# A router computed from the transposed x1 with pre-scaled weights, shift rows stored ahead, and gates multiplied out of PSUM

### Which function is being tuned?

```python
def rms_norm(x, g):
    xf = x.astype(jnp.float32)
    y = xf * lax.rsqrt(jnp.mean(jnp.square(xf), axis=-1, keepdims=True) + EPS)
    return (y * g.astype(jnp.float32)).astype(x.dtype)
...
def merge_branches(oa, ob, ga, gb, p):
    mix = jax.nn.sigmoid(ga) * (oa @ p['w_proj_a']) + jax.nn.sigmoid(gb) * (ob @ p['w_proj_b'])
    return mix @ p['w_out']
...
def hierarchical_moe(h, p):
    ...
    lg = (t @ p['w_router_group'] + p['b_router_group']).astype(jnp.float32)
    g_sel = jnp.argmax(lg, axis=-1)
    g_w = jax.nn.softmax(lg, axis=-1)[ar, g_sel][:, None]
    le = (t @ p['w_router_expert'] + p['b_router_expert']).astype(jnp.float32)
    le_sel = le.reshape(n_tok, N_GROUPS, EXPERTS_PER_GROUP)[ar, g_sel]
    top_v, top_i = lax.top_k(le_sel, TOP_K)
    w_pair = g_w * jax.nn.softmax(top_v, axis=-1)
    e_id = g_sel[:, None] * EXPERTS_PER_GROUP + top_i
    y = routed_experts(t, e_id, w_pair, p['w_e1'], p['w_e3'], p['w_e2'])
    return y.reshape(b, s, d)

def channel_sublayer(x, sh, sc, gt, p):
    h = rms_norm(x, p['g_pre_ffn']) * (1 + sc) + sh
    return x + gt * rms_norm(hierarchical_moe(h, p), p['g_post_ffn'])

def context_layer(x, mod, p, lambda_init):          # latent_layer is alike, with rotary and the context's keys
    sh1, sc1, g1, sh2, sc2, g2 = mod
    h = rms_norm(x, p['g_pre_mix']) * (1 + sc1) + sh1
    ...
    x = x + g1 * rms_norm(merge_branches(oa, ob, ga, gb, p), p['g_post_mix'])
    x = channel_sublayer(x, sh2, sc2, g2, p)
    return x, (ka, va, kb, vb)
```

### Which lines change?

Five things change together. The gate multiply of VectorE reads the product from PSUM, and ScalarE no longer copies it, so TensorE writes a bank again only when the multiply has read it. The router's weights are multiplied once by the scale of the second modulation (two versions, for context and latent tokens); TensorE transposes x1 itself, and the logits are multiplied by the token's reciprocal norm and get a row that holds shift times weights plus bias. The router's eight products over k go alternately to two groups of 64 output partitions, and a product with `fold_r` adds the two groups and transposes them back. The shift rows are stored to h2's place in HBM ahead of time, and GpSimd adds the scaled rows there with accumulating transfers. The order of the row work changes a little, and VectorE copies the second half of the columns of the last two tiles.

The diff; renames and declarations of names are cut.

```diff
...
@@ -254,8 +254,8 @@
         weights_ring = at("weights_ring", 2 * HL * UNIT, offset=base + RAW_MIX * UNIT * 4)
         rows_ring_base = pt_base - 10 * UNIT * 4
         rows_ring = at("rows_ring", 10 * UNIT, offset=rows_ring_base)
-        h2T_v = [h2T[:, :], pt[:, 0:D]]
-        rlT = orow[0:NR, 0:2 * P]
+        x1T_v = [x1T[:, :], pt[:, 0:D]]
+        rlT = orow[:, 0:2 * P]
         mtmp = osq[:, :]
         xrow = rows[:, :].rearrange("p (t n) -> p t n", t=NT)
         yr = yrow[:, :].rearrange("p (t n) -> p t n", t=NT)
@@ -314,6 +314,11 @@
         roc = kept("slot_onehot", 2 * NT * P, BF16)
         iota32 = at("iota32", NE)
         shl = at("shift_logits", 2)
+        router_w = own_slot[:, 0:2 * KD * 64]
+        bias_rows = own_slot[:, 2 * KD * 64:2 * KD * 64 + NT * NR]
+        rw_v = router_w.rearrange("p (s k n) -> p s k n", s=2, k=KD)
+        bias_v = bias_rows.rearrange("p (t n) -> p t n", t=NT)
+        fold_r = at("fold_router_parts", NR)
         rr = at("window_norms", 16)
         ci_i = at("column_index", P, I32, offset=osq_base)
         tv_i = at("token_value", 2 + NT, I32, offset=osq_base + P * 4)
...
@@ -785,7 +791,13 @@
                     return
                 sp.dma_start(ring(slot), w_e[m][e][:, u * UNIT:(u + 1) * UNIT]).then_inc(raw_in[slot], 16)
 
+            def store_shifts():
+                sp.wait_ge(b_in, 16 * 6)
+                for i in range(NT):
+                    sp.dma_start(h2_d[i * P:(i + 1) * P, :], br_v[:, 4 + min(i, 1), :]).then_inc(shifts_out, 16)
+
             def all_experts():
+                store_shifts()
                 for j in range(RAW_MIX):
                     sp.wait_ge(lo_done, split_no[last[j]] + 1)
                     ring_load(j)
@@ -798,13 +810,10 @@
                 ring_load(10)
                 sp.wait_ge(mix_done, 6 * NT)
                 ring_load(11)
-                for i in range(NT):
-                    sp.wait_ge(h2_done, i + 1)
-                    sp.dma_start(h2_d[i * P:(i + 1) * P, :], yr[:, i, :]).then_inc(h2_out, 16)
                 sp.wait_ge(h2_part, NT)
                 ring_load(12)
                 sp.wait_ge(h2_out, 16 * NT)
-                sp.wait_ge(h2t_done, 2 * NT)
+                sp.wait_ge(x1t_done, 2 * NT)
                 sp.wait_ge(x1sq, NT)
                 sp.wait_ge(rt_mm, 1 + NT)
                 for j in range(13, len(moe_loads)):
@@ -1016,15 +1025,18 @@
                 merged_root(i)
                 x1_root(i - 1)
             x1_root(NT - 1)
-            po.wait_ge(h2_done, NT)
+            po.wait_ge(shifts_out, 16 * NT)
+            for i in range(NT):
+                po.wait_ge(h2_part, i + 1)
+                po.dma_start(h2_d[i * P:(i + 1) * P, :], yr[:, i, :], accum_op=ALU.add).then_inc(h2_out, 16)
+            po.wait_ge(tile_mm, 5 * NS)
             link(po.memset(xg[:, :], 0.0))
             link(po.memset(last_slot_w[:, :], 0.0))
             last_row, last_pair = po.to_reg(TOK - 1), po.to_reg(2 * TOK - 1)
-            po.wait_ge(h2_out, 16 * NT)
-            po.wait_ge(tile_mm, 5 * NS)
             po.wait_ge(rt_mm, 1 + NT)
             for x in range(2):
                 po.dma_start(g2[x], mod_d[6 + x].partition_broadcast(P)).then_inc(g2_in, 16)
+            po.wait_ge(h2_out, 16 * NT)
 
             def gather(p):
                 if p >= 1:
@@ -1322,11 +1334,10 @@
                 ac.activation(ah[:, 4 * j:4 * j + 4, i * P:(i + 1) * P], bank(5 + m % 3).rearrange("p (k n) -> p k n", k=4), ACT.Copy).then_inc(mh_done, 1)
             split_hi(24)
 
-            def merged_rows(n, i):
+            def merged_squares(n, i):
                 ac.wait_ge(tile_mm, 5 * (23 + 2 * n) + i + 1)
                 if n + i:
                     ac.wait_ge(y_cp, 5 * n + i)
-                link(ac.activation(yr[:, i, n * 512:n * 512 + 512], bank(i), ACT.Copy))
                 ac.activation(osq[:, :], bank(i), ACT.Square, scale=1.0 / 32, accum_out=stat[:, 48 + 5 * n + i:49 + 5 * n + i]).then_inc(y_cp, 1)
 
             def x1_squares(i):
@@ -1335,20 +1346,23 @@
                     ac.wait_ge(x1sq, i)
                 ac.activation(pt[:, 1024:2048], xrow[:, i, :], ACT.Square, scale=1.0 / 32, accum_out=stat[:, 32 + i:33 + i]).then_inc(x1sq, 1)
 
-            def h2_columns(i):
-                for j in range(2 if i < NT - 1 else 1):
-                    ac.wait_ge(h2t_done, 2 * i + j + 1)
+            def x1_columns(i):
+                for j in range(2 if i < 3 else 1):
+                    ac.wait_ge(x1t_done, 2 * i + j + 1)
                     if i >= 2:
                         ac.wait_ge(rt_mm, 1 + i - 1)
-                    ac.activation(h2T_v[i % 2][:, j * 512:j * 512 + 512], bank(h2_bank(i, j)), ACT.Copy).then_inc(h2t_cp, 1)
+                    if i == 4:
+                        ac.wait_ge(x1t_cp, 7)
+                    ac.activation(x1T_v[i % 2][:, j * 512:j * 512 + 512], bank(x1_bank(i, j)), ACT.Copy).then_inc(x1t_cp, 1)
 
             for i in range(NT):
-                merged_rows(0, i)
+                merged_squares(0, i)
             split_hi(25)
             ac.wait_ge(rt_mm, 1)
-            link(ac.activation(shl[0:NR, :], bank(7)[0:NR, 0:2], ACT.Copy))
+            ac.wait_ge(router_made, 2)
+            ac.activation(shl[0:NR, :], bank(7)[0:NR, 0:2], ACT.Copy).then_inc(router_made, 1)
             for i in range(NT):
-                merged_rows(1, i)
+                merged_squares(1, i)
                 if 0 < i < NT - 1:
                     x1_squares(i - 1)
 
@@ -1356,18 +1370,18 @@
                 ac.wait_ge(rt_mm, 1 + i + 1)
                 if i >= 2:
                     ac.wait_ge(rl_done, i - 1)
-                ac.activation(rlT[:, i % 2 * P:(i % 2 + 1) * P], bank(2 + i % 2)[0:NR, 0:P], ACT.Identity, bias=shl[0:NR, min(i, 1):min(i, 1) + 1]).then_inc(rt_cp, 1)
-
-            h2_columns(0)
+                ac.activation(rlT[:, i % 2 * P:(i % 2 + 1) * P], bank(2 + i % 2)[:, 0:P], ACT.Copy).then_inc(rt_cp, 1)
+
+            x1_columns(0)
             x1_squares(NT - 2)
-            h2_columns(1)
+            x1_columns(1)
             logit_rows(0)
-            h2_columns(2)
             x1_squares(NT - 1)
+            x1_columns(2)
             logit_rows(1)
+            x1_columns(3)
             logit_rows(2)
-            h2_columns(3)
-            h2_columns(NT - 1)
+            x1_columns(NT - 1)
             logit_rows(3)
             logit_rows(NT - 1)
             ac.wait_ge(r_exp_in, 1)
@@ -1767,6 +1781,7 @@
                             pe.wait_ge(ml_done, 2 * i + 2)
                         if n == 1 and u == 0:
                             pe.wait_ge(y_cp, i + 1)
+                            pe.wait_ge(mix_done, 4 * NT + i + 1)
                         sl = slice(i * P, (i + 1) * P)
                         product(bank(i), [(4 * u + kk, kk) for kk in range(4)], whi(s % HL), wlo(s % HL),
                                 lambda k: ah[:, k, sl], lambda k: al[:, k, sl], u == 0, u == 1).then_inc(tile_mm, 1)
@@ -1775,44 +1790,58 @@
                         for k in range(KD):
                             ins = pe.matmul(bank(7)[0:NR, 0:2], wr_v[:, k, :], shift[:, 24 + k, :], start=(k == 0), stop=(k == KD - 1))
                         ins.then_inc(rt_mm, 1)
-
-            def transpose_h2(i):
-                pe.wait_ge(h2_part, i + 1)
+                    if n == 1 and u == 0:
+                        pe.wait_ge(router_made, 3)
+                        for x in range(2):
+                            ins = pe.matmul(bank(7)[:, 256 + x * NR:256 + (x + 1) * NR], shl[0:NR, x:x + 1].broadcast_to([NR, P]), ident[0:NR, 0:NR], start=True, stop=True)
+                        ins.then_inc(router_made, 1)
+
+            def transpose_x1(i):
+                pe.wait_ge(x1_done, i + 1)
                 for j in range(2):
                     if i >= 2:
-                        pe.wait_ge(h2t_cp, 2 * (i - 2) + j + 1)
+                        pe.wait_ge(x1t_cp, 2 * (i - 2) + j + 1)
+                    elif i == 1:
+                        pe.wait_ge(mix_done, 5 * NT + j + 1)
                     elif i == 1:
                         pe.wait_ge(y_cp, 5 + j + 1)
                     for x in range(4):
                         k = 4 * j + x
-                        ins = pe.transpose(bank(h2_bank(i, j))[:, x * P:(x + 1) * P], yr[:, i, k * P:(k + 1) * P], ident[:, :])
-                    ins.then_inc(h2t_done, 1)
+                        ins = pe.transpose(bank(x1_bank(i, j))[:, x * P:(x + 1) * P], xrow[:, i, k * P:(k + 1) * P], ident[:, :])
+                    ins.then_inc(x1t_done, 1)
 
             def router(i):
-                pe.wait_ge(h2t_cp, min(2 * i + 2, 2 * NT - 1))
-                if i == NT - 1:
-                    pe.wait_ge(h2t_v, 1)
-                pe.wait_ge(rt_cp, i - 1) if i >= 2 else pe.wait_ge(y_cp, 8 + i)
+                pe.wait_ge(x1t_cp, [2, 4, 6, 7, 8][i])
+                if i == 0:
+                    pe.wait_ge(router_made, 6)
```

(83 more changed lines are left out.)

### What did one profiled run look like?

One profiled execution on the slowest core, in us unless ns is written; L12 is line 12 of the kernel. 1 busy time (PEld: TensorE's weight loads), 2 busy tenths in 40 slices (PEclk: granted clock), 3 DMA queues, 4 the chain that ended last, 5 costly groups with the idle time before them and its releaser, 6 DMA issues. The chain is left out here.

```text
span 1098.6 us, 13885 instructions
## 1 busy us (share of the span) xinstructions
PE 984.3 (90%) x5503; PEld 586.0 (53%) x5503; DVE 351.2 (32%) x628; ACT 284.4 (26%) x539; POOL 146.4 (13%) x234
## 2 busy tenths in 40 slices
PE   4999999999978899999976999996899998767976
PEld 2677778777756677887863333332233332222322
DVE  3553034111378897552294011010001010000107
ACT  4233314321367776122351000010001000000014
POOL 2133222000011210200031100010001100000002
PEclk9899999999989999999996999998899999888999
DMA  9734535454360041733567999999999999999994
GB/s 359 270 115 141 157 115 196 166 190 168 148 212 1 1 136 40 269 133 96 223 259 282 401 424 420 420 422 420 421 420 421 420 420 419 422 421 420 421 421 169
DMA packets 67190, 301.60 MB, mean 275 GB/s; under 512 B 8044, under 2 KB 14317, under 8 KB 39858
## 3 DMA queue, kind: packets, MB, share of 16 engines
q1 hardware_dynamic: 55920, 271.07, 61.9%
q0 software_dynamic: 11040, 29.54, 7.7%
q10 hardware_dynamic: 162, 0.05, 0.0%
HBM read 283.34 MB, written 25.33 MB: 281 GB/s over the span
## 5 line engine op out<-in xcount | busy, mean ns | idle before, releaser
L1462 PE MATMUL psum<-w_hi,act_hi 128*128 128x512 f32 (+1 forms) x480 | 186.9, 389 | 1.5 <-ACT rows L1238 1.4
L1464 PE MATMUL psum<-w_hi,act_lo 128*128 128x512 f32 (+1 forms) x480 | 183.1, 381 | 0.0
L1463 PE MATMUL psum<-w_lo,act_hi 128*128 128x512 f32 (+1 forms) x480 | 182.8, 381 | 0.0
L1885 PE MATMUL psum<-rows_ring,expert_x_columns 128*64 128x512 f32 (+1 forms) x488 | 117.8, 629 | 14.3 <-DMA rows_ring<-in_w_e 11.9
L1885 PE MATMUL psum<-weights_ring,expert_x_columns 128*64 128x512 f32 (+1 forms) x456 | 124.8, 618 | 5.2 <-DMA rows_ring<-in_w_e 5.2
L1393 ACT ACTIVATE expert_y<-psum 128x512 f32<-128x512 f32 x18 | 10.8, 597 | 420.8 <-PE psum L1896 420.8
L1462 PEld LDWEIGHTS psum<-w_hi,act_hi 128*128 128x128 f32 x480 | 90.3, 188 | 30.8 <-issue 14.2
L2019 DVE TENSOR_TENSOR w_lo<-raw_mix,w_hi 128x2048 fp32r<-128x2048 f32 (+1 forms) x24 | 52.9, 2203 | 155.2 <-ACT w_hi L1133 155.2
L1464 PEld LDWEIGHTS psum<-w_hi,act_lo 128*128 128x128 f32 x480 | 90.3, 188 | 17.6
L1463 PEld LDWEIGHTS psum<-w_lo,act_hi 128*128 128x128 f32 x480 | 90.4, 188 | 16.1
L1885 PE MATMUL psum<-raw_mix,expert_x_columns 128*64 128x512 f32 (+1 forms) x272 | 76.5, 622 | 3.7 <-DMA weights_ring<-in_w_e 1.3
(11 more groups left out here) (367 smaller groups left out, 1339.8 us busy)
## 6 DMA issues: line engine op xcount, KB each, us to landing
rows_ring<-in_w_e SPq DMA_DIRECT2D x71, 1024.0 KB, 27.5
weights_ring<-in_w_e SPq DMA_DIRECT2D x63, 1024.0 KB, 27.3
raw_mix<-in_w_e SPq DMA_DIRECT2D x36, 1024.0 KB, 26.8
raw_mix<-in_w_in SPq DMA_DIRECT2D x16, 1024.0 KB, 5.5
raw_mix<-in_w_ada SPq DMA_DIRECT2D x16, 1024.0 KB, 6.9
expert_slot_of_its_own<-in_w_e SPq DMA_DIRECT2D x11, 1024.0 KB, 28.5
pt<-in_w_e SPq DMA_DIRECT2D x11, 1024.0 KB, 27.3
ada_first<-in_w_ada SPq DMA_DIRECT2D x8, 1024.0 KB, 14.3
```

The source lines that it names most:

```text
L1462: pe.matmul(out, a_hi(ka_), w_hi[:, kw, :], start=s, stop=False)
L1463: pe.matmul(out, a_hi(ka_), w_lo[:, kw, :], start=False, stop=False)
L1464: ins = pe.matmul(out, a_lo(ka_), w_hi[:, kw, :], start=False, stop=e)
L1885: ins = pe.matmul(out[x * w:(x + 1) * w, :], expert_xT[:, a:a + w], ring(slots[x % len(slots)])[:, kk * 512:(kk + 1) * 512], start=(k == 0 ...
```

### How long did it take before?

| | before |
|---|---|
| measured time, median of 3 | 1102.03 us (1101.01 to 1102.24) |
| the profiled execution's own time | 1100.38 us |
| span of its trace | 1098.6 us |
| busy: TensorE, VectorE, ScalarE, GpSimd | 90%, 32%, 26%, 13% |
| mean granted TensorE clock | 0.964 |
| HBM traffic over the span | 281 GB/s |
| expert weights, time from issue to landing (median) | 27 us for 1 MB |

### What happened to the run time?

New time over old: 1.0097, so slower.

| | before | after |
|---|---|---|
| median, us | 1101.8 (1101.01 to 1102.24, 4 runs) | 1112.4 (1111.19 to 1113.96, 4 runs) |
| ratio | 1 | 1.0097, 95% interval 1.0084 to 1.0109 |
| profiled execution, span of its trace, us | 1100.38, 1098.6 | 1111.19, 1109.4 |
| mean granted clock | 0.964 | 0.957 |

The change makes the kernel 1.0% slower, some 10.7 us. The direction was forecast, 6 us of it; the measured time lies just above the range.

What follows compares the result with a forecast made beforehand. Weight transfers, restarted after the router's logits, were taken to set the end. A wait and clock restart of 8.9 us, less 1.5 to 4 us gained, gave 5 to 7.4 us later: 1108.0 us, range 1102.5 to 1112.0.

Steps and rivals of the forecast that it cites:

- The stall's price: TensorE's added wait between the output projection's halves, for VectorE's first gate multiply: 7.4 us, plus 1.5 us at half clock.
- a restart at half clock: TensorE after its wait between the output projection's halves: 1.5 us added for running at half clock.
- The gain at the router: From the first squares to the logits: 23 to 25.5 us plus 0.35 us instead of 27.35 us, gaining 1.5 to 4 us.
- the squares that the prediction named: Start of the stretch to the router's logits, put at 544.14 us; the stretch took 27.35 us before.
- the second logit operation: An added operation on the router's logits, estimated to cost 0.35 us.
- the 5 to 7.4 us that the prediction gave: Net delay: 8.9 us for TensorE's wait and clock restart, less 1.5 to 4 us gained up to the logits.
- that the end moves with the logits alone: The expert weight stream restarts once routing names the first experts, so the end moves with the logits, 571.49 us before.
- The bound itself: Weight transfers set the end from 586 us on, with a DMA share of 0.99 from 700 to 1085 us.
- The other side: Router's tail shrinks over 10 us as VectorE drains its backlog during TensorE's wait: near 1099 us; chance of faster 0.12.

### Why the prediction had the sign and missed the size

**The main cause.** TensorE stands still between the two halves of the output projection, and the whole chain behind it, row work, router, routing and the expert weights, moves with it. The change lets VectorE's gate multiply read the product from PSUM, so TensorE may write a bank again only after that multiply. VectorE's program puts the multiplies behind the last weight split, which waits for ScalarE until all tiles of the half are done. In the trace TensorE waits 7.63 us there for the gate multiply. With that split moved behind the multiplies, and nothing else altered, TensorE no longer waits there: the kernel took 1102.52 us instead of 1112.4 us, and its ratio to the kernel before, timed beside each, fell from 1.0097 to 0.9996 (0.9987 to 1.0006), which is 11.1 us. The wait alone, put into the kernel before, made that 8.4 us slower (ratio 1.0076, 1.0059 to 1.0093).

**The stall's price: right in kind, sized too small.** The prediction named this wait and put 7.4 us on it and 1.5 us on a restart at half clock, 8.9 us in all. The 7.4 us left out a term: the last split ends at 533.2 us, and with 2 us for the new operations and 0.6 us for the multiply, all three its own numbers, the multiply ends at 535.8 us and not at 535.2 us, which makes 8.0 us. The first tile of the second half came 11.2 us later, of which 1.0 us was there long before the seam; the 10.2 us left split so:
- TensorE's first product starts at 536.34 us, 7.8 us after its place behind the product at 528.32 us at the usual 0.23 us.
- The 60 products of the first round take 15.3 us to 551.61 us instead of 13.6 us: 1.7 us. These windows show the clock; the columns are length, busy PE PEld DVE ACT POOL, clock, DMA share and GB/s:

```profile
528.50:536.30 7.80, 0.21 (x1) 0.00 (x0) 4.84 (x7) 2.65 (x4) 0.00 (x0) 0.78 0.23 59
536.30:539.50 3.20, 3.16 (x8) 2.52 (x9) 2.36 (x5) 0.00 (x0) 0.00 (x0) 0.50 1.01 422
539.50:555.30 15.80, 15.80 (x71) 12.85 (x70) 0.41 (x2) 0.00 (x0) 0.00 (x0) 1.00 0.52 204
```

  The granted clock fell to half during the stall, stayed at 1.2 GHz for some 3 us of work and came back to 2.4 GHz.
- A product that spreads the shift's logits over the rows stands between two tiles: 0.65 us (552.26 less 551.61). The prediction had not counted it.

**The gain at the router: right.** The prediction gave 1.5 to 4 us for transposing x1 unscaled, the leaner row work and the split router. From ScalarE's first read of the second half (before, at 544.14 us, that is its copy, not the squares that the prediction named) to the logits took 27.35 us before and 23.47 us after: 3.9 us, or 3.5 us net of 0.38 us for the second logit operation. It is in the logits' delay, 7.3 us rather than 11.2 us, and with both costs taken away the kernel was 2.9 us faster than before (ratio 0.9974, 0.9965 to 0.9984), near 3.5 us less the 0.65 us of the new product. That run keeps every new part but the addition in the transfers, so the gain isn't split further. Without the 1.0 us that was there long before the seam, the logits came 6.4 us later, within the 5 to 7.4 us that the prediction gave: luck in part, as a stall sized 1.3 us too small met a gain near its upper end. The router's eight products over k took 1.94 us for a tile before and 1.09 us in two column groups, here one tile before and one after:

```profile
560.74 1.94 PE L1797 MATMUL psum<-pt,wr 128*36 128x128 f32 x16
570.07 1.09 PE L1826 MATMUL psum<-pt,expert_slot_of_its_own 128*64 128x128 f32 x16
```

The Trainium skill, "TensorEngine Tiling (Array Packing)", section "When to Use Tiling", gives 2x column tiling for a stationary operand of 64 columns. The trace agrees in kind, with a ratio of 1.8.

**The step that failed: that the end moves with the logits alone.** The prediction followed the path to the logits and took what lies behind them as unchanged. It counted the row stores as gone, and the transfers that replace them had no term in its sum. But the first gather waits for the rows in HBM. Before, these were plain stores, and GpSimd's wait for them ended by 575.06 us, long before the routing was done. After, five accumulating transfers are issued from 573.70 us, and the gather waits for them until 593.22 us. That is 2.3 us after VectorE began to write its row numbers (590.89 us), instead of 1.1 us before (583.13 and 584.23 us). In the program all loads with expert numbers but the first wait for the same rows; the traces show no delay there, as the second load went out 1.3 us after the first with accumulating and with plain transfers (592.92 and 594.21, 593.45 and 594.74 us). The DMA issues from 560 to 600 us (KB each, median us to landing), first before, then after:

```profile
h_scratch<-yrow SPq DMA_DIRECT2D x5, 512.0 KB, 3.5
prompt_last_gate_rows<-modulation_rows_scratch POOLq DMA_DIRECT2D x1, 512.0 KB, 4.2
expert_rows<-h_scratch,gather_rows POOLq DMA_INDIRECT x1, 5.2
```
```profile
h_scratch<-yrow POOLq DMA_DIRECT2D x5, 512.0 KB, 12.5
prompt_last_gate_rows<-modulation_rows_scratch POOLq DMA_DIRECT2D x1, 512.0 KB, 13.6
expert_rows<-h_scratch,gather_rows POOLq DMA_INDIRECT x1, 8.1
```

What is issued behind the transfers lands late too. The gate rows that follow on GpSimd's queue take 13.6 us instead of 4.2 us and are still under way at 593 us; behind plain transfers on the same queue they took 9.1 us. The gather lands after 8.1 us instead of 5.2 us, and after 4.8 us with plain transfers. It also goes out 0.3 us behind the first load with expert numbers after, and 0.9 us ahead of it before (584.23 and 585.16 us); whether this or the gate rows make it land late isn't shown. The first expert products so come 25.6 us after the logits instead of 21.05 us: 1.2 us by the gather's issue, 2.9 us by its landing, 0.4 us by the second logit operation. With plain instead of accumulating transfers, which leave the shift out of the experts' inputs, the kernel was 5.2 us faster (ratio 1.0050, 1.0032 to 1.0068, instead of 1.0097). With the last split behind the multiplies in both, it was 2.4 us (0.9974 instead of 0.9996).

**The sum.** Stall 8.4 to 11.1 us, transfers 2.4 to 5.2 us (either one taken away first or second), router and row work 2.9 us back: 10.7 us, ratio 1.0097 (1.0084 to 1.0109). The two orders differ by 2.8 us, about as much as the four intervals leave open, so whether the two costs raise each other isn't shown. The bound itself held: from 700 us on the DMA share is 0.99 before and 1.01 after, the load into the first slot that the experts free is 11.67 us later, and the span ends 10.8 us later. In the traces of all six kernels (before, after and the four variants) the span ends 499.6 to 501.6 us after that load, so this load, and not the logits, is the mark to follow.

**The other side.** A router's tail shorter by over 10 us, with VectorE's backlog drained while TensorE waits, was the prediction's way to a faster kernel. Tiles come at the same 2.7 us after the wait as without it, so the backlog builds up just the same: with the wait alone in the kernel before, the first tile and the logits were both 8.2 us later.

### What carries over to other kernels?

When a consumer is moved to read PSUM itself, look up where its instruction stands in its engine's program: the bank is now free only then, and anything queued ahead of it, here a weight split that waits for the last tile, stalls TensorE. Moving that one split behind five multiplies gave all of that back, 11.1 us. And follow the path past the point where a change saves time: what has to be in HBM before the next stage reads it can replace the wait that was shortened.

### What did the runs show of the hardware?

Accumulating transfers move bytes at about half the rate of plain ones, with the DMA queues full. The same window before, after, and with plain transfers (columns as above):

```profile
577.00:591.00 14.00, 7.82 (x97) 6.83 (x98) 11.02 (x46) 0.23 (x1) 2.04 (x2) 0.50 0.55 193
```
```profile
577.00:591.00 14.00, 3.77 (x55) 2.85 (x56) 11.08 (x38) 0.28 (x1) 3.38 (x6) 0.63 1.04 209
```
```profile
577.00:591.00 14.00, 3.93 (x56) 2.93 (x52) 10.56 (x35) 0.56 (x2) 2.10 (x4) 0.69 0.80 308
```

Full queues move 209 GB/s while they accumulate (208 GB/s already from 577 to 579.5 us, before the gate rows are issued). With plain transfers it is 308 GB/s at a share of 0.80 over this window, and 419 GB/s at 1.02 from 580 to 587 us; the weights move at 421 GB/s from 700 us on. The counted reads don't grow with it: the page has 283.34 MB read from HBM before and after. The Trainium skill, "DMA: Bandwidth & Descriptors", section "Rules for kernel authors", says that an accumulate reads its destination and writes it later. Half the rate at a full share agrees with that second pass over the bytes, though the counters don't show it.

On GpSimd, issuing one such transfer of 512 KB took 1.57 us (median), and 0.54 us for a plain one.
